# Level differences of a gated recurrence: from VectorE to GpSimd

## The chip, the cores and the metric

The kernel runs on one core of a Trainium2 chip. The metric is the device time of one execution in microseconds. The engines are named as in the profile: PE is TensorE, DVE is VectorE, ACT is ScalarE, POOL is GpSimd, SP is SyncE.

## The reference

One inference step of a two-layer hybrid decoder for a prompt of 16 + 512 tokens and 8 sample tokens. Each layer has a combined input projection, sparse attention (an indexer picks the keys), a gated linear recurrence (HGRN2, 4 heads with key and value width 128), merge gates, an output projection and a SwiGLU feed-forward part. The part that matters here is the recurrence's chunk:

```python
def gla_chunk(S0, q, k, v, logf):
    b = jnp.cumsum(logf, axis=1)
    diff = b[:, :, None] - b[:, None, :]
    decay = jnp.exp(jnp.where(causal[None, :, :, None, None], diff, -jnp.inf))
    scores = jnp.einsum('bthk,bshk,btshk->bths', q, k, decay)
    o = jnp.einsum('bths,bshv->bthv', scores, v) + jnp.einsum('bthk,bhkv->bthv', q * jnp.exp(b), S0)
    ...
```

The decay between a query t and a key s is exp(b[t] - b[s]) for each of 128 channels. It can't be factored over a whole chunk without very large exponents.

## The kernel before

The layer is kept transposed, with channels on the 128 partitions and the 536 tokens along the free dimension. Weight tiles come in as f32 (raw), ACT makes a rounded copy (w_hi, `split`), POOL makes the rest (w_lo, `rest`, line 655), and PE multiplies with both. This goes on through projections, gates, merge, output and feed-forward parts, in numbered units; UP + n are the 16 units of the merge, the first two of which are split before the stage described now.

**The stage.** Between the gates and the merge stands a stage without projections: 17 blocks of attention, and inside them the recurrence. The kernel works on chunks of 128 tokens. Within a chunk the decay is taken apart in seven levels (lev 0 to 6) with half lengths 64, 32, 16, 8, 4, 2, 1: in each block of 2·hs tokens, the late half holds queries and the early half keys, and both are measured from the last token of the early half (mid). Each level needs, for each half:

- a difference, X = b - mid (late half) or X = mid - b (early half), on DVE (`level_diff`, lines 2304 and 2306), 128 x 1024 or 128 x 1056 elements;
- an exponential in place on ACT (`level_exp`, line 1588);
- a product with the query or the key in place on DVE (`level_product`, lines 2313 and 2315);
- then two PE tiles of 16 matmuls (`level(lev, hp)`, line 1170), one for each pair of heads, and for each a masked copy of the scores on DVE (`level_scores`, line 2285).

b lies in B[:, 4:8], the queries in B[:, 0:4], the keys in K. There are three buffers, X0, X1 and X2; level lev uses X[lev % 3], so level lev can't be written before PE has read level lev - 3. The PE tile of (level, lev, hp) also waits for the copy of the tile before it.

**The order.** It is written out by hand. Each engine runs the blocks 0 to 19 and hangs steps of the recurrence ahead of, amid or behind the block's attention steps. For DVE: the masked scores of the block (`att_scores`, line 2389), the steps of DVE_AHEAD, the reciprocal of the softmax sums (line 2398), the steps of DVE_BEHIND. For PE: PE_AHEAD, the keys of the block to come (`qk`), the transposes of this block's probabilities (`turn`, line 760), PE_AMID, the values (`pv`, line 1118), PE_BEHIND. For ACT: the exponentials of the block (line 1648), the copy of the last block's output, ACT_AHEAD, the scaling by the reciprocal (line 1656), the copy of the turned probabilities (line 1662), ACT_BEHIND. An engine takes its instructions strictly in order; each waits for counts of semaphores. Block 3 is a wide one: it takes the last 16 queries of all heads.

So a difference that stands ahead of the reciprocal of its block in DVE's order delays that reciprocal; one behind it delays what follows.

**POOL in the stage.** After the last gate unit POOL clears Atail (line 738), makes w_lo of UP and UP + 1 and then waits for the split of UP + 2, which ACT makes after the stage. It has no work in the stage.

Of the kernel before, what the change touches and what calls it, by code (L numbers as in the profile page):

```python
# [76 lines left out]
def build(nc, t, out):  # L77
# [7 lines left out]
    ACT, ALU, AX = mybir.ActivationFunctionType, mybir.AluOpType, mybir.AxisListType  # L85
    ds = bass.ds

    P = 128
# [3 lines left out]
    TP = NP + META  # L92
# [13 lines left out]
    HALVES = [64, 32, 16, 8, 4, 2, 1]  # L106
# [4 lines left out]
    UA, UB, UC, UP, UO = 0, 16, 32, 48, 64  # L111
# [34 lines left out]
    for c in range(5):  # L146
# [4 lines left out]
    TAILS = [7, 3, 4, 5, 6]  # L151
# [17 lines left out]
                  10: [("exp", 5, 1)], 11: [("exp", 6, 1), ("key_exp", 0)], 12: [("key_exp", 2), ("key_exp", 3)],  # L169
                  13: ["query_exp"], 14: [("decayed", 0)], 15: [("decayed", 1)], 16: [("decayed", 2)], 17: [("decayed", 3)],  # L170
                  18: [("decayed", 4)], 19: [("rec_sample", 2), ("rec_sample", 3)]}
    DVE_AHEAD = {0: ["keys"], 1: [("scan", 1)], 2: [("scan", 3), ("diff", 0, 0)], 3: [("diff", 1, 0)],
                 4: [("tail", 7), ("diff", 1, 1)], 5: [("scores", 0, 1), ("diff", 2, 1)], 6: [("diff", 3, 0)],
                 7: [("scores", 1, 1), ("diff", 3, 1)], 8: [("scores", 2, 1), ("diff", 4, 1)], 9: [("diff", 5, 0)],
                 10: [("tail", 3), ("scores", 3, 1), ("diff", 5, 1)], 11: [("tail", 4), ("scores", 4, 1), ("diff", 6, 1)],
                 13: [("tail", 5), ("scores", 5, 1)],
                 14: [("tail", 6), ("scores", 6, 1), ("decayed_queries", 0), ("decayed_queries", 1)]}
    DVE_BEHIND = {0: [("scan", 0)], 1: [("scan", 2), ("diagonal", 0)], 2: [("diff", 0, 1), ("diagonal", 1)],
                  3: [("product", 0, 0), ("product", 0, 1)], 4: [("diff", 2, 0), ("scores", 0, 0)],
                  5: [("product", 1, 0), ("product", 1, 1)], 6: [("product", 2, 0), ("product", 2, 1), ("scores", 1, 0)],  # L180
                  7: [("diff", 4, 0), ("scores", 2, 0)], 8: [("product", 3, 0), ("product", 3, 1)],
                  9: [("product", 4, 0), ("product", 4, 1), ("scores", 3, 0)], 10: [("diff", 6, 0), ("scores", 4, 0)],
                  11: [("product", 5, 0), ("product", 5, 1)], 12: [("product", 6, 0), ("product", 6, 1), ("scores", 5, 0)],
                  13: [("decayed_keys", 0), ("decayed_keys", 1), ("scores", 6, 0)], 14: [("v_blk", 0)],
                  15: [("state", 0), ("sample_state", 0), ("v_blk", 1)], 16: [("state", 1), ("sample_state", 1), ("v_blk", 2)],
# [11 lines left out]
    with ctx:  # L197
# [62 lines left out]
        def place(name, shape, offset, dt=f32):  # L260

            n = 1
            for d in shape[1:]:
                n *= d
            n *= 1 if dt == u8 else 4
            assert offset + n <= size, (name, offset + n, size)
            return nc.alloc_sbuf_tensor_at(name, shape, dt, offset=base + offset)
# [5 lines left out]
        B = place("proj_rec", [P, 16, T], PB0)  # L273
# [34 lines left out]
        def place_n(name, shape, offset):  # L308

            return nc.alloc_sbuf_tensor_at(name, shape, f32, offset=base_n + offset)  # L310
# [5 lines left out]
        K = place_n("K", [P, 4, T], KT * TB + 16 * TP)  # L316
        X = [X0, X1, X2]
# [74 lines left out]
        def wait(eng, name, L, per, n):  # L392

            eng.wait_ge(S[name], L * per + n)

        def hold(eng):

            eng.sem_inc(S["held"], 1)
# [15 lines left out]
        def rec_tile(name):  # L414

            n = REC[name]
            return work[1][:, :] if rec_full(n) else work[1][:, 512 * (n % 2):512 * (n % 2) + 512]

        def wait_rec_filled(eng, L, name):
            eng.wait_ge(rec_filled[REC[name] % 2], L * REC_ODD[REC[name] % 2] + REC[name] // 2 + 1)  # L420
            return rec_tile(name)
# [18 lines left out]
        def sample_tile(h):  # L440

            return work[0][:, 512 * (h // 3) + 128:512 * (h // 3) + 136]

        class Order:

# [201 lines left out]
        def _(pool):  # L647
            pool.wait_ge(S["par_ready"], 1)
            for L in range(DEPTH):
                def rest(u, slot, kt):  # L650


                    s = slot % 2
                    pool.wait_ge(hi_done, L * UNITS + u + 5)
                    pool.tensor_tensor(w_lo[s][:, 0:kt, :], raw[slot][:, 0:kt, :], w_hi[s][:, 0:kt, :].bitcast(f32),  # L655
                                       ALU.subtract).then_inc(lo_done, 1)
# [79 lines left out]
                wait_unit(pool, L, UC + 15)  # L736
                hold(pool)
                pool.memset(Atail[:, :, :], 0.0).then_inc(S["scores_cleared"], 1)
                with pool.Fori(0, 4) as g:
                    for i in range(4):  # L740
                        rest(UP + g * 4 + i, i, 4)
                with pool.Fori(0, 2) as g:
# [1021 lines left out]
        def _(vec):  # L1764
            TT, TS, STT = vec.tensor_tensor, vec.tensor_scalar, vec.scalar_tensor_tensor
# [59 lines left out]
            for L in range(DEPTH):  # L1825
# [115 lines left out]
                for p0 in (0, 64):  # L1941
                    s = p0 // 64

                    for side in range(2):
                        src = (A if side == s else swapped)[p0:p0 + 64]
                        src = src[:, s:4:2, TP:T] if side == s else src[:, s:4:2, :]
# [65 lines left out]
                for j in range(1, 5):  # L2012
                    n, w = TILES[j][1], min(512, WIDTH[j])
# [18 lines left out]
                    tail = sc[0:n, SC_AT[j] + r0:SC_AT[j] + WIDTH[j]]  # L2032
# [255 lines left out]
                        ps[:, :].rearrange("p (m b t) -> p m b t", m=8, t=2 * hs)[:, :, :, hs:])\  # L2288
                        .then_inc(rec_drained[REC[("level", lev, hp)] % 2], 1)

                def level_views(lev):

                    hs, w = HALVES[lev], (512 if HALVES[lev] >= 16 else TP)
                    return [src[:, :, 0:w].rearrange("p h (b c) -> p h b c", c=2 * hs)
                            for src in (X[lev % 3], B[:, 4:8, :], B[:, 0:4, :], K)] + [hs, w]

                def level_diff(lev, half):

                    xv, bv, qv, kv, hs, w = level_views(lev)
                    if lev == 0 and half == 0:  # L2300
                        wait(vec, "decay_sum", L, 20, 20)
                    mid = bv[:, :, :, hs - 1:hs].broadcast_to((P, 4, w // (2 * hs), hs))
                    if half == 0:
                        TT(xv[:, :, :, hs:], bv[:, :, :, hs:], mid, ALU.subtract).then_inc(S["lev_diff"], 1)
                    else:
                        TT(xv[:, :, :, 0:hs], mid, bv[:, :, :, 0:hs], ALU.subtract).then_inc(S["lev_diff"], 1)

                def level_product(lev, half):

                    xv, bv, qv, kv, hs, w = level_views(lev)  # L2310
# [41 lines left out]
                def sample_state(c):  # L2352

                    vec.wait_ge(S[f"s0_landed{c % 2}"], L * 32 + 16 * (c // 2) + 16)
                    for half in range(2):
                        wait(vec, "rank_filled", L, 8, 2 * c + half + 1)
                        ps = rank_tile(half)
                        for m in range(4):
# [1 line left out]
                            STT(s0[:, c % 2, b, :], s0[:, c % 2, b, :], B[:, 4 + c, TP + b:TP + b + 1],  # L2360
                                ps[:, m * P:(m + 1) * P], ALU.mult, ALU.add).then_inc(S["s0_ready"], 1)

                rec_step = {"scan": scan, "diagonal": diagonal, "diff": level_diff, "product": level_product,
                            "scores": level_scores, "tail": tail_scores,
                            "decayed_keys": decayed_keys, "decayed_queries": decayed_queries, "v_blk": make_v_blk, "state": state_step, "sample_state": sample_state}
                rec_once = {"keys": make_keys}
# [1 line left out]
                def rec_steps(steps):  # L2368

                    for step in steps:  # L2370
                        if isinstance(step, tuple):
                            rec_step[step[0]](*step[1:])
                        else:
                            rec_once[step]()
# [17 lines left out]
                for block in range(STEPS):  # L2392
                    if block < BLOCKS:
                        att_scores(block)
                    rec_steps(DVE_AHEAD.get(block, ()))
                    if block < BLOCKS:
                        wait(vec, "exps", L, 2 * BLOCKS, 2 * block + 2)
                        vec.reciprocal(row_st[:, :, 3], row_st[:, :, 2]).then_inc(S["recips"], 1)
                    rec_steps(DVE_BEHIND.get(block, ()))
                for n in range(4):  # L2400
# [144 lines left out]
```

## Time and profile before

| | |
|---|---|
| median of 3 runs (lowest to highest) | 2236.66 us (2236.39 to 2238.34) |
| profiled execution | 2234.92 us |
| its span, first to last instruction | 2233.1 us |
| PE busy | 2043.2 us, 91% |
| DVE busy | 1199.4 us, 54% |
| ACT busy | 787.5 us, 35% |
| POOL busy | 761.4 us, 34% |
| mean granted PE clock, share of full speed | 0.945 |
| all level differences, both layers | 28 on DVE, 34.5 us |

Busy time is the time in which an engine runs instructions; an engine that isn't on the chain which sets the end can be idle at no cost. In the timelines, the first number is the start from the span's beginning, the second the time from start to end, and the square bracket says how long the engine had been idle and what ended that. An instruction's time includes what it waits for inside the engine.

### The profile page before, as it was taken

The page shows a single profiled execution, that of the slowest core. Times are in us where ns is not written, and L with a number is a line of the kernel's source. Part 1 is how long each engine was busy: PE and PEld are TensorE (multiplying, and loading weights), DVE is VectorE, ACT ScalarE, POOL GpSimd, SP SyncE. Part 2 cuts the span into 40 slices and gives each one's busy share as a digit, 9 for nine tenths or more (in the row PEclk, how much of TensorE's full clock was granted, in tenths as well). Part 3 has the DMA queues.
Part 4 walks back from the last instruction along what each step waited for, and adds up shares of the span by engine and source line. Part 5 has one row for each costly group of instructions (what it writes and reads, how often), then busy time and mean ns, then how long its engine had stood idle before and what let it go on. Part 6 is the DMA issues. An engine that isn't in the chain of part 4 may idle for free. (4 is left out here: it accounts for less than half of the span.)

```text
span 2233.1 us, 40190 instructions
## 1 busy us (share of the span) xinstructions
PE 2043.2 (91%) x15630; PEld 1936.6 (87%) x15630; DVE 1199.4 (54%) x2159; ACT 787.5 (35%) x1215; POOL 761.4 (34%) x414
## 2 busy tenths in 40 slices
PE   3998899887898999999999899998888899999998
PEld 2987799866698999999999889996767899999998
DVE  3387677666455543045346786885654564412533
ACT  3243222366233432222323342234642343322223
POOL 0642248200034433434355223650001443334433
PEclk9999999878799999999999999997897999999999
DMA  5312236101332232332241322531033322223322
GB/s 128 107 58 76 58 101 178 57 27 44 113 89 85 85 91 65 98 94 74 72 147 51 95 58 72 153 116 41 1 97 96 99 85 86 83 74 100 89 63 79
DMA packets 309368, 189.08 MB, mean 85 GB/s; under 512 B 15904, under 2 KB 295552, under 8 KB 308224
## 3 DMA queue, kind: packets, MB, share of 16 engines
q1 hardware_dynamic: 299616, 160.51, 25.3%
q0 software_dynamic: 4224, 16.78, 2.2%
q10 hardware_dynamic: 5408, 10.16, 1.3%
q8 instruction: 79, 1.29, 0.2%
q14 instruction: 41, 0.34, 0.1%
HBM read 167.47 MB, written 18.10 MB: 83 GB/s over the span
## 5 line engine op out<-in xcount | busy, mean ns | idle before, releaser
L655 POOL TENSOR_TENSOR w_lo<-raw,w_hi 128x1024 fp32r<-128x1024 f32 (+3 forms) x290 | 630.4, 2175 | 1349.5 <-ACT w_hi L1391 1349.1
L797 PE MATMUL acc<-normed,w_hi 128*128 128x268 f32 x5696 | 961.8, 291 | 18.3 <-POOL w_lo L655 16.9
L797 PEld LDWEIGHTS acc<-normed,w_hi 128*128 128x128 f32 x5696 | 806.8, 191 | 41.4 <-issue 21.0
L1391 ACT ACTIVATE w_hi<-raw 128x1024 fp32r<-128x1024 f32 (+1 forms) x290 | 293.5, 1013 | 976.3 <-PE acc L797 976.3
L797 PE MATMUL acc<-normed,w_lo 128*128 128x268 f32 x2848 | 587.8, 288 | 0.0
L797 PEld LDWEIGHTS acc<-normed,w_lo 128*128 128x128 f32 x2848 | 448.7, 190 | 0.0
L797 PE MATMUL acc<-hidden,w_hi 128*128 128x268 f32 x1408 | 237.8, 292 | 15.6 <-DVE hidden L2488 15.6
L797 PEld LDWEIGHTS acc<-hidden,w_hi 128*128 128x128 f32 x1408 | 202.7, 194 | 16.4 <-issue 16.4
L797 PE MATMUL acc<-hidden,w_lo 128*128 128x268 f32 x704 | 146.5, 290 | 0.0
L2488 DVE TENSOR_TENSOR hidden<-act_f,hidden 128x536 f32 x44 | 92.8, 2109 | 51.2 <-ACT hidden L1735 51.2
L2481 DVE TENSOR_TENSOR silu<-silu,rnorm 128x536 f32<-128x536 f32 x44 | 83.5, 1898 | 59.3 <-ACT silu L1732 59.3
L797 PEld LDWEIGHTS acc<-hidden,w_lo 128*128 128x128 f32 x704 | 112.4, 193 | 0.0
L797 PE MATMUL acc<-merged,w_hi 128*128 128x268 f32 x512 | 88.1, 296 | 13.9 <-DVE merged L2442 13.9
L2463 DVE TENSOR_TENSOR x<-acc,x 128x536 f32<-128x536 f32 x32 | 22.9, 717 | 133.3 <-PE acc L797 133.3
L797 PEld LDWEIGHTS acc<-merged,w_hi 128*128 128x128 f32 x512 | 75.1, 197 | 14.3 <-issue 14.3
L2498 DVE TENSOR_TENSOR x<-acc,x 128x536 f32 x16 | 11.5, 717 | 138.8 <-PE acc L797 138.8
L2478 DVE TENSOR_TENSOR silu<-acc,rnorm 128x536 f32<-128x536 f32 x44 | 31.5, 717 | 84.5 <-PE acc L797 83.8
L2484 DVE TENSOR_TENSOR act_f<-acc,silu 128x536 f32<-128x536 f32 x44 | 31.5, 717 | 79.9 <-PE acc L797 79.7
L1170 PE MATMUL work<-X 128*128 128x128 f32 x448 | 67.3, 313 | 5.4 <-issue 5.1
L1170 PEld LDWEIGHTS work<-X 128*128 128x128 f32 x448 | 63.0, 225 | 8.9 <-issue 8.6
L1381 ACT ACTIVATE relu<-work 128x256 f32<-128x256 f32 (+4 forms) x66 | 31.6, 504 | 85.9 <-PE work L936 68.1
L760 PEld LDWEIGHTS work<-cst,E 128*128 128x128 f32 x160 | 20.6, 161 | 43.8 <-issue 43.6
(327 smaller groups left out, 2876.2 us busy)
## 6 DMA issues: line engine op xcount, KB each, us to landing
raw<-in_w_in_dram SPq DMA_DIRECT2D x90, 512.0 KB
raw<-in_w_gu_dram SPq DMA_DIRECT2D x88, 512.0 KB
raw<-in_w_down_dram SPq DMA_DIRECT2D x32, 384.0 KB
raw<-in_w_down_dram SPq DMA_DIRECT2D x32, 320.0 KB
gate_scratch<-gate_out ACTq DMA_DIRECT2D x32, 268.0 KB
normed<-gate_scratch SPq DMA_DIRECT2D x4, 2144.0 KB, 8.1
raw<-in_w_o_dram SPq DMA_DIRECT2D x16, 512.0 KB
raw<-in_w_pa_dram SPq DMA_DIRECT2D x16, 256.0 KB
```

The costliest lines, as they stand in the source:

```text
L655: pool.tensor_tensor(w_lo[s][:, 0:kt, :], raw[slot][:, 0:kt, :], w_hi[s][:, 0:kt, :].bitcast(f32), ALU.subtract).then_inc(lo_done, 1)
L760: return pe.transpose(dst, src, ident[0:k, 0:k])
L797: mm = pe.matmul(acc[o][:, half, 0:HT], w[s][:, k, :], mov[:, part, k0 + k, half * HT:(half + 1) * HT], start=start and n == 0, stop=stop ...
L1170: mm = pe.matmul(ps[:, m * P:(m + 1) * P], at[:, h, c * P:(c + 1) * P], at[:, h, c * P:(c + 1) * P], start=True, stop=True)
L1381: act.activation(dst, ps if src is None else src, func, **kw).then_inc(drained[slot_of(item)], 1)
L1391: act.activation(w_hi[slot % 2][:, 0:kt, :], raw[slot][:, 0:kt, :], ACT.Copy).then_inc(hi_done, 1)
L2463: TT(halves(x[:, k, :]), acc[i][:, :, 0:HT], halves(x[:, k, :]), ALU.add).then_inc(taken[i], 1)
L2478: TT(halves(silu[:, :]), acc[0][:, :, 0:HT], halves(rnorm[:, :]), ALU.mult).then_inc(taken[0], 1)
L2481: TT(silu[:, :], silu[:, :], rnorm[:, :], ALU.mult).then_inc(S["up_scaled"], 1)
L2484: TT(halves(act_f[:, :]), acc[1][:, :, 0:HT], halves(silu[:, :]), ALU.mult).then_inc(taken[1], 1)
L2488: TT(hidden[:, 1, ds(g, 1), :].rearrange("p a t -> p (a t)"), act_f[:, :], hidden[:, 0, ds(g, 1), :].rearrange("p a t -> p (a t)").bitcast ...
L2498: TT(xk, acc[i][:, :, 0:HT], xk, ALU.add).then_inc(taken[i], 1)
```

## The change

The differences move to POOL. `level_diff` and its 14 places in the DVE order are removed. POOL, after it has made w_lo of UP and UP + 1, runs all 14 differences of the layer in the order of the levels, and only then the rest of the merge's w_lo. Level 0 waits for the scans (decay_sum), levels 3 to 6 wait for PE to have filled (level, lev - 3, 1), level 6 also for the tail of level 3. The exponentials wait for the same counts as before.

```diff
-    DVE_AHEAD = {0: ["keys"], 1: [("scan", 1)], 2: [("scan", 3), ("diff", 0, 0)], 3: [("diff", 1, 0)],
-                 4: [("tail", 7), ("diff", 1, 1)], 5: [("scores", 0, 1), ("diff", 2, 1)], 6: [("diff", 3, 0)],
-                 7: [("scores", 1, 1), ("diff", 3, 1)], 8: [("scores", 2, 1), ("diff", 4, 1)], 9: [("diff", 5, 0)],
-                 10: [("tail", 3), ("scores", 3, 1), ("diff", 5, 1)], 11: [("tail", 4), ("scores", 4, 1), ("diff", 6, 1)],
+    DVE_AHEAD = {0: ["keys"], 1: [("scan", 1)], 2: [("scan", 3)], 3: [],
+                 4: [("tail", 7)], 5: [("scores", 0, 1)], 6: [],
+                 7: [("scores", 1, 1)], 8: [("scores", 2, 1)], 9: [],
+                 10: [("tail", 3), ("scores", 3, 1)], 11: [("tail", 4), ("scores", 4, 1)],
...
-                with pool.Fori(0, 4) as g:
+                rest(UP, 0, 4)
+                rest(UP + 1, 1, 4)
+                for lev in range(7):
+                    xv, bv, qv, kv, hs, w = level_views(lev)
+                    mid = bv[:, :, :, hs - 1:hs].broadcast_to((P, 4, w // (2 * hs), hs))
+                    if lev == 0:
+                        wait(pool, "decay_sum", L, 20, 20)
+                    if lev >= 3:
+                        wait_rec_filled(pool, L, ("level", lev - 3, 1))
+                    if lev == 6:
+                        wait(pool, "tail_filled", L, 5, TAILS.index(3) + 1)
+                    hold(pool)
+                    pool.tensor_tensor(xv[:, :, :, hs:], bv[:, :, :, hs:], mid, ALU.subtract).then_inc(S["lev_diff"], 1)
+                    pool.tensor_tensor(xv[:, :, :, 0:hs], mid, bv[:, :, :, 0:hs], ALU.subtract).then_inc(S["lev_diff"], 1)
+                rest(UP + 2, 2, 4)
+                rest(UP + 3, 3, 4)
+                with pool.Fori(1, 4) as g:
                     for i in range(4):
                         rest(UP + g * 4 + i, i, 4)
```

DVE_BEHIND loses diff(0,1), diff(2,0), diff(4,0) and diff(6,0) from blocks 2, 4, 7 and 10 in the same way. `level_views` moves out so that both engines use it; nothing else changes.

## Rows read from the trace of the kernel before

**Rows 1.** Page, part 1: busy time, share, instructions of each engine.

```profile
PE 2043.2 (91%) x15630; PEld 1936.6 (87%) x15630; DVE 1199.4 (54%) x2159; ACT 787.5 (35%) x1215; POOL 761.4 (34%) x414
```

**Rows 2.** Groups by line: busy us, mean ns | idle before, releaser.

```profile
L2304 DVE TENSOR_TENSOR X<-proj_rec 128x1056 f32<-128x1056 f32 (+1 forms) x14 | 17.3, 1235 | 0.1
L2306 DVE TENSOR_TENSOR X<-proj_rec 128x1056 f32<-128x1056 f32 (+1 forms) x14 | 17.2, 1228 | 0.0
```

**Rows 3.** Instructions of line 655, POOL: min/median/max ns, first and last start.

```profile
L655 POOL TENSOR_TENSOR w_lo<-raw,w_hi x290: 1257/2391/2982, 45.3 to 2213.3; 128x1024 fp32r<-128x1024 f32 x97, 128x512 fp32r<-128x512 f32 x16, 128x768 fp32r<-128x768 f32 x16, 128x640 fp32r<-128x640 f32 x16
```

**Rows 4.** Timeline of POOL, 430 to 660 us.

```profile
442.22 2.49 POOL L655 TENSOR_TENSOR w_lo<-raw,w_hi 128x512 fp32r<-128x512 f32 x2
619.02 1.27 POOL L655 TENSOR_TENSOR w_lo<-raw,w_hi 128x512 fp32r<-128x512 f32 x1 [174.31 <-ACT w_hi L1391]
```

**Rows 5.** Timeline of DVE, blocks 2 and 3 of layer 0.

```profile
458.75 1.45 DVE L2258 TENSOR_TENSOR_SCAN proj_rec<-cst,log_f 128x128 f32<-128x128 f32 x5
...
461.37 0.16 DVE L2398 RECIPROCAL row_st<-row_st 128x2 f32<-128x2 f32 x1
...
466.49 1.21 DVE L2313 TENSOR_TENSOR X<-X,proj_rec 128x1024 f32<-128x1024 f32 x1
```

**Rows 6.** Timeline of DVE, block 5 of layer 0.

```profile
488.05 0.73 DVE L2285 COPY_PREDICATED Asc<-level_mask,work 128x512 f32<-128x512 uint8 x1 [1.46 <-PE work L1170]
...
489.80 0.16 DVE L2398 RECIPROCAL row_st<-row_st 128x2 f32<-128x2 f32 x1
...
491.00 1.22 DVE L2315 TENSOR_TENSOR X<-X,K 128x1024 f32<-128x1024 f32 x1
```

**Rows 7.** Timeline of PE, layer 0.

```profile
462.44 1.02 PE L760 MATMUL work<-cst,E 128*128 128x128 f32 x6 [0.34 <-ACT E L1656]
...
479.91 3.78 PE L1170 MATMUL work<-X 128*128 128x128 f32 x16
...
485.95 1.95 PE L1170 MATMUL work<-X 128*128 128x128 f32 x16
...
492.36 3.55 PE L1170 MATMUL work<-X 128*128 128x128 f32 x16 [0.18 <-DVE X L2315]
...
513.34 3.54 PE L1170 MATMUL work<-X 128*128 128x128 f32 x16
```

**Rows 8.** Timeline of ACT, block 2 of layer 0.

```profile
461.57 1.12 ACT L1656 ACTIVATE E<-E,row_st 128x384 f32<-128x384 f32 x2 [1.71 <-DVE row_st L2398]
```

**Rows 9.** Timeline of DVE in the merge of layer 1.

```profile
1755.87 0.72 DVE L2451 TENSOR_TENSOR mix<-mix,att_f 128x536 f32<-128x536 f32 x1
1756.50 2.88 DVE L2442 TENSOR_TENSOR merged<-mix,merged 128x536 fp32r<-128x536 f32 x1
```

**Rows 10.** Timeline of POOL, the same stretch.

```profile
1756.10 5.48 POOL L655 TENSOR_TENSOR w_lo<-raw,w_hi 128x1024 fp32r<-128x1024 f32 x2 [2.29 <-ACT w_hi L1391]
```

**Rows 11.** Instructions of lines 2481, 2478 and 2304: min/median/max ns.

```profile
L2481 DVE TENSOR_TENSOR silu<-silu,rnorm x44: 716/2356/2369, 742.1 to 2150.4; 128x536 f32<-128x536 f32 x44
L2478 DVE TENSOR_TENSOR silu<-acc,rnorm x44: 716/717/717, 740.5 to 2148.7; 128x536 f32<-128x536 f32 x44
L2304 DVE TENSOR_TENSOR X<-proj_rec x14: 1203/1240/1256, 460.2 to 1607.4; 128x1056 f32<-128x1056 f32 x8, 128x1024 f32<-128x1024 f32 x6
```

**Rows 12.** Windows: busy PE, PEld, DVE, ACT, POOL, then PEclk, DMA, GB/s.

```profile
488.00:492.00 4.00, 2.41 (x26) 1.49 (x24) 3.95 (x5) 3.18 (x10) 0.00 (x0) 1.00 0.00 0
492.00:496.00 4.00, 3.82 (x22) 3.44 (x18) 4.00 (x9) 2.98 (x10) 0.00 (x0) 0.57 0.00 0
```

**Rows 13.** Timeline of DVE: score copies of levels 2, 4 and 5.

```profile
506.00 0.73 DVE L2285 COPY_PREDICATED Asc<-level_mask,work 128x512 f32<-128x512 uint8 x1 [0.78 <-PE work L1170]
...
523.11 0.70 DVE L2285 COPY_PREDICATED Asc<-level_mask,work 128x512 f32<-128x512 uint8 x1
...
537.11 1.29 DVE L2285 COPY_PREDICATED Asc<-level_mask,work 128x512 f32<-128x512 uint8 x1
```

**Rows 14.** Timeline of PE, layer 1.

```profile
1577.85 3.58 PE L1170 MATMUL work<-X 128*128 128x128 f32 x16 [0.18 <-DVE X L2315]
```

More of the change, by code:

```diff
@@ L171, in build @@
                   18: [("decayed", 4)], 19: [("rec_sample", 2), ("rec_sample", 3)]}
-    DVE_AHEAD = {0: ["keys"], 1: [("scan", 1)], 2: [("scan", 3), ("diff", 0, 0)], 3: [("diff", 1, 0)],
-                 4: [("tail", 7), ("diff", 1, 1)], 5: [("scores", 0, 1), ("diff", 2, 1)], 6: [("diff", 3, 0)],
-                 7: [("scores", 1, 1), ("diff", 3, 1)], 8: [("scores", 2, 1), ("diff", 4, 1)], 9: [("diff", 5, 0)],
-                 10: [("tail", 3), ("scores", 3, 1), ("diff", 5, 1)], 11: [("tail", 4), ("scores", 4, 1), ("diff", 6, 1)],
+    DVE_AHEAD = {0: ["keys"], 1: [("scan", 1)], 2: [("scan", 3)], 3: [],
+                 4: [("tail", 7)], 5: [("scores", 0, 1)], 6: [],
+                 7: [("scores", 1, 1)], 8: [("scores", 2, 1)], 9: [],
+                 10: [("tail", 3), ("scores", 3, 1)], 11: [("tail", 4), ("scores", 4, 1)],
                  13: [("tail", 5), ("scores", 5, 1)],
                  14: [("tail", 6), ("scores", 6, 1), ("decayed_queries", 0), ("decayed_queries", 1)]}
-    DVE_BEHIND = {0: [("scan", 0)], 1: [("scan", 2), ("diagonal", 0)], 2: [("diff", 0, 1), ("diagonal", 1)],
-                  3: [("product", 0, 0), ("product", 0, 1)], 4: [("diff", 2, 0), ("scores", 0, 0)],
+    DVE_BEHIND = {0: [("scan", 0)], 1: [("scan", 2), ("diagonal", 0)], 2: [("diagonal", 1)],
+                  3: [("product", 0, 0), ("product", 0, 1)], 4: [("scores", 0, 0)],
                   5: [("product", 1, 0), ("product", 1, 1)], 6: [("product", 2, 0), ("product", 2, 1), ("scores", 1, 0)],
-                  7: [("diff", 4, 0), ("scores", 2, 0)], 8: [("product", 3, 0), ("product", 3, 1)],
-                  9: [("product", 4, 0), ("product", 4, 1), ("scores", 3, 0)], 10: [("diff", 6, 0), ("scores", 4, 0)],
+                  7: [("scores", 2, 0)], 8: [("product", 3, 0), ("product", 3, 1)],
+                  9: [("product", 4, 0), ("product", 4, 1), ("scores", 3, 0)], 10: [("scores", 4, 0)],
                   11: [("product", 5, 0), ("product", 5, 1)], 12: [("product", 6, 0), ("product", 6, 1), ("scores", 5, 0)],
@@ L442, in sample_tile, with level_views @@
             return work[0][:, 512 * (h // 3) + 128:512 * (h // 3) + 136]
+        def level_views(lev):
+            hs, w = HALVES[lev], (512 if HALVES[lev] >= 16 else TP)
+            return [src[:, :, 0:w].rearrange("p h (b c) -> p h b c", c=2 * hs)
+                    for src in (X[lev % 3], B[:, 4:8, :], B[:, 0:4, :], K)] + [hs, w]
         class Order:
@@ L2289, in level_scores @@
                         .then_inc(rec_drained[REC[("level", lev, hp)] % 2], 1)
[L2291 to L2306, printed above, removed]
                 def level_product(lev, half):
@@ L2361, in sample_state @@
                                 ps[:, m * P:(m + 1) * P], ALU.mult, ALU.add).then_inc(S["s0_ready"], 1)
-                rec_step = {"scan": scan, "diagonal": diagonal, "diff": level_diff, "product": level_product,
+                rec_step = {"scan": scan, "diagonal": diagonal, "product": level_product,
                             "scores": level_scores, "tail": tail_scores,
```

## The prediction

> **What bounds the kernel now.** I read the page first [rows 1]: PE is busy for 91% of the span, every other engine for little over half of it or less, so time is won or lost only where PE stands still or is made to. The groups by line come next [rows 2]: the 14 + 14 differences of both layers take 17.3 + 17.2 us of DVE, and nothing is put down as waiting for them. That 34.5 us is DVE time, not span; what counts is the stage in which they stand, attention with the recurrence, from 444 us (layer 0) and again 1085.5 us later (layer 1, same order, same durations: [rows 14] against the level row at 492.36 in [rows 7]). There I read the timelines of PE, DVE and ACT side by side, and ask at each PE gap which engine came last. All times below are those of layer 0.
>
> Two gaps have a difference behind them. At 462.44 PE waits 0.34 us for E [rows 7]: ACT had waited 1.71 us for the reciprocal of block 2 [rows 8], and that one stood behind diff(0,0), at 461.37, though the last scan ended at 460.20 [rows 5]. At 492.36 PE waits 0.18 us for the product of level 1 [rows 7], which stood behind diff(2,1) in block 5 [rows 6]. All other gaps of the stage's PE timeline end on ACT's exponentials, on PE's own previous tile, or on products and copies that no difference holds up.
>
> **The change part by part.** *DVE loses 14 instructions a layer* of 1.24 and 1.23 us [rows 2]. By the two gaps this is worth 0.34 us at block 2 (PE is busy with the keys of block 3 until 462.1, so the turn cannot start before that) and up to 0.18 us at block 5, no more: -0.5 us a layer.
>
> *GpSimd gains them.* No row has a GpSimd subtraction with a broadcast operand or with short runs. Its plain one takes 2.39 us for 128x1024 (the median of [rows 3], most of whose rows have that shape) and 1.245 us for 128x512 (two in 2.49, [rows 4]): 2.24 ns an element and 0.10 us fixed, so 2.46 us for 128x1056. Below that I see no reason for it to go. Above: the nearest rows for short runs are DVE's copies through the same views, 0.70 us at level 4 and 1.29 us at level 5, where runs have two elements [rows 13], a factor 1.84, which would be 4.5 us; against it, DVE's own differences, seven levels' first halves in one row, all take 1203 to 1256 ns [rows 11]. Levels 0 to 4 have runs of 4 to 64 and lie on the cheap side even there. I take 2.46 and keep 4.5 for levels 5 and 6 as the end.
>
> The Trainium skill (GPSIMD Engine Reference, Performance pitfalls for Q7 kernels) charges about half as much again for reads whose step is over 8 bytes; by it nothing is added here, as the innermost step is 4 bytes, and 8 at level 6.
>
> *GpSimd's queue.* It is empty from 444.71 to 619.02 [rows 4]; the subtractions for units UP+2 and UP+3, now queued behind the differences, wait for a split that ACT makes only at 619. So the queue itself delays nobody, and no DMA stands in it. The differences of levels 0, 1 and 2 run from 460.3 on, one after the other, far ahead of use; those of level lev >= 3 start when PE has finished (level, lev-3, 1).
>
> *The clash.* DVE's products read two SBUF tensors, and so do GpSimd's subtractions. Line 2481, two SBUF inputs, takes 716 ns alone but 2356 in the median; line 2478, one input in PSUM, 716 to 717 in all 44 [rows 11]. So two-input DVE work stands still while GpSimd subtracts. Who goes first when both queue up is seen at 1756 us [rows 9, 10]: GpSimd is issued at 1756.10, while line 2451 runs to 1756.59; line 2442 is issued right behind it on DVE at 1756.50, yet waits until GpSimd's first is through and ends at 1759.38; the two GpSimd operations need 5.48 us in place of 4.78. They take turns, one instruction each. The second ends at 1761.58, 2.20 us after DVE, its own 2.39 less 0.19; the first, likewise 2.20 after 1756.59, ends at 1758.79, and DVE 0.59 later, its own 0.72 less 0.13. So in turn a product of 1.23 us adds 1.10, a second difference 2.27.
>
> The Trainium skill (SBUF — State Buffer, Who interferes with whom) states such a lock on the port pair between a GpSimd operation that reads SBUF and a DVE one with two SBUF inputs, the second to issue blocked in full. By that rule the sum is the +5.8 us below; without it, -1.0 us. The rows bear the rule out; who goes next they alone show.
>
> *Where it bites.* (1) Level 0: product(0,0) could start at 466.1, while GpSimd is in diff(1,0) (465.05 to 467.45); by turns product(0,1) ends at 471.8 in place of 468.9 (466.49 and two products of 1.23). PE asks for it at 479.91 [rows 7], being held by the wide block 3: costs nothing; without that cover, 3 us. (2) Level 1, block 5: (level, 0, 1) ends near 487.9, and diff(3,0) starts with DVE's copy of it, 488.05 [rows 6], less the 0.33 won before: 487.72. Reciprocal and product(1,0) follow the copy 0.8 us later and find the port taken. diff(3,0), product(1,0), diff(3,1), product(1,1) in turn: 2.46 + 1.10 + 2.27 + 1.10 = 6.93 us, to 494.65. PE starts 0.14 us after a product (492.22 to 492.36), so at 494.8 in place of 492.36: **+2.4 us, the 0.33 us already counted**. Nothing later takes it back: turn(6), the exponentials of block 6 and the later blocks all come from this PE work. (3) Level 3, block 8: (level, 2, 1) is copied at 506.00 [rows 13]; 6.93 + 0.14 us later is 513.07, PE asks at 513.34 [rows 7]: free by 0.3 us, both ends moved alike. (4) Levels 2, 4, 5, 6: no difference runs when their products do (level 4's starts after level 2's products, level 6's ends before level 5's).
>
> *Clock.* In 488 to 492 us, where PE is busy 2.41 of 4.00 us, the granted clock is 1.00 (2.4 GHz), and in the 4 us after it 0.57 [rows 12]. 2.4 us more of waiting in front of the level keeps the lower level, 1.2 GHz, longer: PE then has about 1 us of work at half speed, 0.5 us a layer, an estimate; anything from -1 (the level itself, 3.55 us at 1.2 GHz, falls into a better stretch) to +2.
>
> *Sum.* 2.4 + 0.5 = 2.9 us a layer, 5.8 us. The profiled execution took 2234.92 us (span 2233.1), 1.74 us under the median of 2236.66: 2240.7 for it, **2242.5 us** against the median.
>
> **The rivals.** *DVE keeps the port for both products.* They stand back to back; if GpSimd gets in only after the second, product(1,1) ends at 487.72 + 2.46 + 1.10 + 1.23 = 492.5, PE starts at 492.64, +0.3 us a layer: 2237.3, no difference. Against it stands line 2442 in [rows 9], issued back to back and still second. *Not slower: no clash, or one too short to matter.* If GpSimd with a broadcast operand leaves DVE its second input, only the two gaps close: -1.0 us, 2235.7. It decides where product(1,1) ends before 492.2. For it: no row shows this form; against it: 2481 and 2442. *Dear short runs.* At 4.5 us for level 5, the four turns of (3) take 4.5 + 1.10 + 4.31 + 1.10 = 11.0 us from 506.00, to 517.0, and 0.14: 517.15 against 513.34, +3.8 us a layer more, 7.6 in all: 2250. Level 6 would still be ready for its exponentials. *Ahead by three in name only:* from level 3 on a difference starts later than its product of three levels before, so the lead is real for three levels alone; that is in the sum already.
>
> **How the numbers follow.** Turns at 2.46 us, the forecast: 0.57. Port kept: 0.15. No clash: 0.12. Dear short runs: 0.12. Something else, the clock above all: 0.04. The range of 2236 to 2250 leaves out part of the no-clash case and the ends of the clock; the likeliest case's own range is 2239 to 2246 (clock -1 to +2 a layer gives 2239.5 to 2245.5). The bound of 0.2%, about what a measurement of this kernel can tell from no change, is 4.5 us, 2241.1: a fifth of the forecast's weight lies under it. Slower: 0.46 + 0.12 + 0.02 = 0.60. Same: 0.11 + 0.15 + 0.08 = 0.34. Faster: 0.06 (a no-clash run with a lucky clock; the gaps alone do not reach 4.5 us).
>
> **What would show it.** Lines 2304 and 2306 gone from DVE, 28 new GpSimd rows of 2.4 to 2.5 us, those that wait for DVE about 3.4. Line 2315 and 2313 no longer 1.24 us throughout: at levels 0, 1 and 3 they last 2 to 3.6 us. PE's second gap grows from 0.18 to about 2.6 us in front of (level, 1, 0), and is put down to DVE X. The gap at 462.44 is gone. Wrong it would be if products stay at 1.24 us, if GpSimd needs 4 us at levels 5 and 6, or if the span differs by something outside 488 to 496 us.

## The result, and the profile after

The changed kernel takes 2242.66 us in the median of 18 runs, against 2235.86 us of the kernel before, likewise of 18 runs: a ratio of 1.0032, with a 95% interval of 1.0023 to 1.0040. By the ratio that is +7.1 us, 5 to 9; slower, by more than the 0.2% set in the prediction, and 0.2 us from the predicted 2242.5. The sum under that number is a different one from the predicted, though.

The profiled execution took 2238.86 us (span 2237.1). It is the fastest of the 18, and 3.9 us longer than the profiled execution of the kernel before, so what follows is read as pieces, not as the whole +7 us.

Page of the changed kernel, part 1, which answers to [rows 1]:

```profile
PE 2040.8 (91%) x15630; PEld 1934.3 (86%) x15630; DVE 1186.0 (53%) x2131; ACT 785.7 (35%) x1215; POOL 824.0 (37%) x442
```

28 instructions went from DVE to POOL. But DVE's busy time fell by 13.4 us only, not by the 34.5 us of [rows 2]. The groups by line of the changed kernel show where some of it came back:

```profile
L758 POOL TENSOR_TENSOR X<-proj_rec 128x1056 f32<-128x1056 f32 (+1 forms) x14 | 33.0, 2354 | 0.0
...
L757 POOL TENSOR_TENSOR X<-proj_rec 128x1056 f32<-128x1056 f32 (+1 forms) x14 | 30.8, 2201 | 96.6 <-PE work L1192 61.4 <-DVE proj_rec L2280 35.2
...
L2320 DVE TENSOR_TENSOR X<-X,K 128x1056 f32<-128x1056 f32 (+1 forms) x14 | 27.7, 1980 | 0.0
...
L2318 DVE TENSOR_TENSOR X<-X,proj_rec 128x1056 f32<-128x1056 f32 (+1 forms) x14 | 21.4, 1526 | 0.0
```

The 28 products (now lines 2318 and 2320) took 1.21 and 1.22 us in [rows 5, 6], about 34 us in all; now they take 49.1 us. The other products still take 1.2 us; the surplus sits in levels 0, 1 and 3. Block 5 of layer 0, on DVE (answers to [rows 6]):

```profile
489.97 0.74 DVE L2307 COPY_PREDICATED Asc<-level_mask,work 128x512 f32<-128x512 uint8 x1 [1.46 <-PE work L1192]
...
490.66 2.59 DVE L2318 TENSOR_TENSOR X<-X,proj_rec 128x1024 f32<-128x1024 f32 x1
493.18 2.96 DVE L2320 TENSOR_TENSOR X<-X,K 128x1024 f32<-128x1024 f32 x1
```

and on POOL:

```profile
490.00 2.17 POOL L757 TENSOR_TENSOR X<-proj_rec 128x1056 f32<-128x1056 f32 x1 [12.25 <-PE work L1192]
492.13 2.93 POOL L758 TENSOR_TENSOR X<-proj_rec 128x1056 f32<-128x1056 f32 x1
```

Read the ends (start plus time): diff(3,0) 492.17, product(1,0) 493.25, diff(3,1) 495.06, product(1,1) 496.14. They end one after the other, and each of the last three was begun well before the one ahead of it had ended. From the first start to the last end it is 6.14 us. PE waits for it (answers to [rows 7]):

```profile
466.02 0.88 PE L782 MATMUL work<-cst,E 128*128 128x128 f32 x6
...
496.29 3.55 PE L1192 MATMUL work<-X 128*128 128x128 f32 x16 [2.19 <-DVE X L2320]
...
517.25 3.54 PE L1192 MATMUL work<-X 128*128 128x128 f32 x16
```

The wait in front of (level, 1, 0) is 2.19 us in place of 0.18, and the same in layer 1. The wait of 0.34 us for turn(2), now at 466.02, is gone. In front of (level, 3, 0), at 517.25, there is none, though the product that it needs was held up too:

```profile
512.94 3.00 DVE L2320 TENSOR_TENSOR X<-X,K 128x1056 f32<-128x1056 f32 x1
```

One more place differs, which the prediction had not named: the start of the stage. Before PE may start the attention, DVE makes four small copies (`sel_swap`, 64 x 16, the first and last out of SBUF, the middle two out of PSUM) and then gate_out. In the kernel before, DVE, POOL and PE there:

```profile
442.18 0.17 DVE L2178 COPY proj_att<-sel_o 64x16 f32<-64x16 f32 x1
442.38 0.38 DVE L2178 COPY proj_att<-work 64x16 f32<-64x16 f32 x2
442.79 0.73 DVE L2178 COPY proj_att<-sel_o 64x16 f32<-64x16 f32 x1
```

```profile
442.03 0.14 POOL L738 MEMSET Atail<- 16x64 f32 x1 [12.38 <-PE acc L797]
```

```profile
444.95 0.55 PE L1084 MATMUL acc<-proj_att 64*128 64x128 f32 x1 [3.08 <-DVE gate_out L1846]
```

w_lo follows at 442.22 [rows 4], 0.04 us after DVE's first copy. In the changed kernel:

```profile
445.00 1.22 DVE L2200 COPY proj_att<-sel_o 64x16 f32<-64x16 f32 x1
446.25 0.37 DVE L2200 COPY proj_att<-work 64x16 f32<-64x16 f32 x2
446.66 0.79 DVE L2200 COPY proj_att<-sel_o 64x16 f32<-64x16 f32 x1
```

```profile
444.83 0.14 POOL L744 MEMSET Atail<- 16x64 f32 x1 [13.26 <-PE acc L819]
444.93 2.47 POOL L661 TENSOR_TENSOR w_lo<-raw,w_hi 128x512 fp32r<-128x512 f32 x2
```

```profile
448.88 0.55 PE L1106 MATMUL acc<-proj_att 64*128 64x128 f32 x1 [4.20 <-DVE gate_out L1868]
```

POOL's w_lo now starts 0.10 us after its memset's start instead of 0.19, and so 0.07 us ahead of the copy instead of 0.04 behind it. The copy lasts 1.22 us instead of 0.17, and PE's wait for gate_out grows from 3.08 to 4.20 us: +1.12 us in each layer. The diff takes the two w_lo of the merge's first units out of the loop that held them; with no loop to enter, POOL is that much earlier.

What the waits come to can be read off the two profiled executions, by cutting the stage at the same PE tiles. Each entry is the time from one tile's start to the next one's, in us, with the granted clock in brackets; the end of the stage is the second tile of squares behind it (line 1291 of the kernel before, at 617.94):

| part | before, layer 0 | changed, layer 0 | before, layer 1 | changed, layer 1 |
|---|---|---|---|---|
| PE's wait for gate_out, ahead of the stage | 3.08 | 4.20 | 3.08 | 4.20 |
| first tile to turn(2) | 17.49 (0.71) | 17.14 (0.71) | 17.57 (0.71) | 18.42 (0.66) |
| turn(2) to (level, 0, 1) | 23.51 (0.64) | 21.85 (0.69) | 23.50 (0.64) | 19.12 (0.82) |
| (level, 0, 1) to (level, 1, 0), with the wait | 6.41 (1.00) | 8.42 (1.00) | 6.42 (1.00) | 8.42 (1.00) |
| (level, 1, 0) to the end | 125.58 (0.82) | 125.55 (0.82) | 125.53 (0.82) | 129.00 (0.80) |
| whole stage | 172.99 (0.79) | 172.96 (0.80) | 173.02 (0.79) | 174.96 (0.80) |

The wait in front of (level, 1, 0) is there in both layers, 2.0 us more. But in layer 0 the stage is no longer for it: 0.35 us came from block 2, and between turn(2) and (level, 0, 1) PE gave back 1.66 us at a higher granted clock (its busy time there is 18.84 us instead of 20.61). In layer 1 more than that was given back ahead of the wait, and 3.5 us was lost behind it at a lower clock. So in this execution a wait's length is not what it adds to the time. Why the clock came out differently is open.

### The profile page after: what moved, and what is told of

The parts are those of the page before. It is cut to its first block and busy times, and to the rows that moved or that the text cites. A ratio compares the mean times of both kernels' runs of the same rounds, so it can differ in the third digit from the quotient of the medians.

```text
span 2237.1 us, 40192 instructions
## 1 busy us (share of the span) xinstructions
PE 2040.8 (91%) x15630; PEld 1934.3 (86%) x15630; DVE 1186.0 (53%) x2131; ACT 785.7 (35%) x1215; POOL 824.0 (37%) x442
## 5 line engine op out<-in xcount | busy, mean ns | idle before, releaser
L757 POOL TENSOR_TENSOR X<-proj_rec 128x1056 f32<-128x1056 f32 (+1 forms) x14 | 30.8, 2201 | 96.6 <-PE work L1192 61.4
```

Source lines behind the costliest of these rows:

```text
L757: pool.tensor_tensor(xv[:, :, :, hs:], bv[:, :, :, hs:], mid, ALU.subtract).then_inc(S["lev_diff"], 1)
```

## The experiments

Three theories at the outset. A: the loss is the turns in block 5 (2.0 us a layer) and the race for the copies (1.1 us a layer), less the 0.34 us won in block 2. B: it is PE's clock alone. C, D, E, F: the copies' delay is hidden; the turns only move to the next products if undone; they are spread over all levels; any POOL instruction takes the port, not only one that reads. Ratios are against the kernel before on the same chip.

**1. POOL waits for the copies.** Changed kernel with one line more, ahead of its first w_lo of the merge:

```diff
+                wait(pool, "att_ready", L, 4, 4)
```

> The changed kernel, with one wait more: GpSimd makes the first w_lo of the merge only when DVE's four small copies ahead of the stage (att_ready) are done. Theory A: the change has two costs a layer, 2.0 us of PE wait for the products of level 1 in block 5 and 1.1 us because the unrolled first subtraction reaches the SBUF port 0.1 us before DVE's first copy (1.22 us in place of 0.17). Here the first copy is 0.17 us again, the third too (0.79 to 0.17), PE's wait for gate_out falls from 4.20 to about 2.6 us, the wait in block 5 stays at 2.2 us: ratio to the kernel before about 1.0016, 2239.5 us. Rival B: the loss is the lower granted clock alone and no wait costs anything: ratio stays near 1.0032. Rival C: the copies' delay is hidden behind another wait: PE's wait for gate_out stays over 3.5 us.

1.0009 (1.0000 to 1.0017), somewhat better than expected. PE's wait for gate_out is 2.54 us; the one in front of (level, 1, 0) is still 2.19:

```profile
446.73 0.34 PE L1107 MATMUL acc<-proj_att 64*128 64x128 f32 x1 [2.54 <-DVE gate_out L1869]
...
494.30 3.35 PE L1193 MATMUL work<-X 128*128 128x128 f32 x16 [2.19 <-DVE X L2321]
```

So the race is part of the loss. C falls, and so does B, which would have left the ratio at 1.0032.

**2. Differences after the products that they met.** Changed kernel, levels 3 to 6:

```diff
                     if lev >= 3:
                         wait_rec_filled(pool, L, ("level", lev - 3, 1))
+                        wait(pool, "lev_ready", L, 14, 2 * lev - 2)
```

> The changed kernel, with one wait more: a difference of level lev >= 3 also waits until both products of level lev - 2 are done, so that it no longer stands between them. Theory A: in block 5 the products last 1.24 us each, PE's wait in front of (level, 1, 0) falls from 2.19 us to at most 0.1, the products of level 2 clash instead and that is hidden (PE asks for them some 3 us later): ratio to before 1.0010 to 1.0015, about 2238.5 us; the 1.1 us of the copies stays. Rival B (clock alone): ratio near 1.0032. Rival D: the clash only moves one block on and PE waits as long in front of (level, 2, 0): ratio near 1.003.

1.0008 (0.9999 to 1.0017). The stage still begins with 4.20 us of waiting; the wait in front of (level, 1, 0) is gone:

```profile
497.10 3.61 PE L1193 MATMUL work<-X 128*128 128x128 f32 x16
```

But product(2,0) now lasts 2.67 us, and from (level, 1, 0) to (level, 1, 1) it is 6.1 us instead of the 4.9 of the kernel before.

**3. Both.**

> The changed kernel with both waits. Theory A: both costs gone, the gain of 0.34 us at block 2, up to 0.18 at block 5 and some 0.5 us at the copies (third copy 0.17 in place of the 0.73 us of before) are left a layer: 2 us faster than before, ratio about 0.9991 (2234 us), within what can be told from no change. Rival B: ratio near 1.003, since the PE waits are not what costs.

1.0006 (0.9998 to 1.0015): missed, it should have been faster than before. The two savings did not add up. In part this is because the turns moved on by one level, much as rival D has it. DVE, POOL and PE in block 6:

```profile
493.52 2.65 DVE L2320 TENSOR_TENSOR X<-X,proj_rec 128x1024 f32<-128x1024 f32 x1
496.10 1.21 DVE L2322 TENSOR_TENSOR X<-X,K 128x1024 f32<-128x1024 f32 x1
497.23 0.71 DVE L2309 COPY_PREDICATED Asc<-level_mask,work 128x512 f32<-128x512 uint8 x1
```

```profile
491.00 2.18 POOL L759 TENSOR_TENSOR X<-proj_rec 128x1056 f32<-128x1056 f32 x1 [15.45 <-DVE X L2322]
493.14 1.95 POOL L760 TENSOR_TENSOR X<-proj_rec 128x1056 f32<-128x1056 f32 x1
```

```profile
498.04 3.63 PE L1194 MATMUL work<-X 128*128 128x128 f32 x16 [2.60 <-issue]
```

diff(3,0) now begins when product(1,1) ends, and diff(3,1) meets product(2,0), which takes 2.65 us. Behind it in DVE's order stands the score copy (line 2309), for which the next PE tile, (level, 1, 1), has to wait. The profile puts that gap down to issue, but the copy ends at 497.94 and PE starts at 498.04. From (level, 1, 0) to (level, 1, 1) it is 6.1 us here. Run 2 has that loss too, so it does not say why run 3 is no faster than run 2. Their traces differ in two places that cancel: PE's wait for gate_out is 2.53 us instead of 4.20, and the stage lasts 173.5 and 173.7 us instead of 171.8 and 172.2.

**4. The kernel before, POOL waiting for the copies.** The line of 1, in the kernel before, ahead of its loop.

> The kernel before, with only the wait of e1: GpSimd's first w_lo of the merge after DVE's four copies. Theory A: the third copy falls from 0.73 to 0.17 us, PE's wait for gate_out from 3.08 to about 2.5 us, 1.1 us over both layers: ratio 0.9995, not to be told from 1 by the time, but by the timeline. Rival C: PE's wait for gate_out stays at 3.08 us, since something else ends it.

0.9977 (0.9967 to 0.9987), 5.1 us faster, far more than expected. The last of the four copies takes 0.17 us in place of 0.73, and PE waits 2.54 us in place of 3.08:

```profile
442.59 0.17 DVE L2179 COPY proj_att<-sel_o 64x16 f32<-64x16 f32 x1
```

```profile
444.19 0.34 PE L1085 MATMUL acc<-proj_att 64*128 64x128 f32 x1 [2.54 <-DVE gate_out L1847]
```

That is 0.54 us a layer. What the rest is, 10 to 12 ask.

**5. Level 3's differences back on DVE**, at their old places; the other twelve stay on POOL.

```diff
-                 4: [("tail", 7)], 5: [("scores", 0, 1)], 6: [],
-                 7: [("scores", 1, 1)], 8: [("scores", 2, 1)], 9: [],
+                 4: [("tail", 7)], 5: [("scores", 0, 1)], 6: [("diff", 3, 0)],
+                 7: [("scores", 1, 1), ("diff", 3, 1)], 8: [("scores", 2, 1)], 9: [],
```

> The changed kernel, but the two differences of level 3 go back to DVE at their old places in blocks 6 and 7 (with a count of their own); the other six levels stay on GpSimd. Theory A: GpSimd has nothing to do in block 5, the products of level 1 last 1.24 us each and PE's wait in front of (level, 1, 0) falls from 2.19 us to at most 0.2; the 1.1 us of the copies ahead of the stage stays: ratio to before 1.0010 to 1.0015. If the loss were spread over all levels' differences (rival E), a seventh of it would go and the ratio stay at about 1.0028.

1.0002 (0.9993 to 1.0011): better than expected, with the stage start still at 4.20 us and no wait in front of (level, 1, 0):

```profile
495.11 3.68 PE L1192 MATMUL work<-X 128*128 128x128 f32 x16
```

So two of a layer's fourteen differences make the loss of block 5, and E, which expected 1.0028, falls.

**6. A write in place of level 3's subtraction.** Changed kernel; POOL writes zeros into the two halves of level 3 where it would subtract, so level 3's differences are left out.

```diff
+                    if lev == 3:
+                        pool.memset(xv[:, :, :, hs:], 0.0).then_inc(S["lev_diff"], 1)
+                        pool.memset(xv[:, :, :, 0:hs], 0.0).then_inc(S["lev_diff"], 1)
+                        continue
```

> The changed kernel, but GpSimd fills X with zeros at level 3 (it computes no difference there; the recurrence's scores of that level are left out in effect). It runs at the same place of the order and writes the same views, but reads nothing from SBUF. Theory A with a port that only GpSimd's reads share with DVE's second input: the products of level 1 last 1.24 us each and PE's wait in front of (level, 1, 0) falls below 0.2 us. Rival F, the port is taken by any GpSimd instruction, writes too: the first product waits for the rest of the first fill and the second for the second fill, about 1 us each, and PE waits 1 us or more.

One execution, 2232.03 us. POOL, DVE and PE in block 5:

```profile
489.92 0.98 POOL L758 MEMSET X<- 128x1056 f32 x1 [12.24 <-PE work L1196]
490.83 0.98 POOL L759 MEMSET X<- 128x1056 f32 x1
```

```profile
490.61 1.20 DVE L2322 TENSOR_TENSOR X<-X,proj_rec 128x1024 f32<-128x1024 f32 x1
491.73 1.22 DVE L2324 TENSOR_TENSOR X<-X,K 128x1024 f32<-128x1024 f32 x1
```

```profile
494.03 2.05 PE L1196 MATMUL work<-X 128*128 128x128 f32 x16
```

The instructions stand at the same place. The two together run beside the whole of the first product, which lasts 1.20 us; the second begins as they end. So an instruction on POOL that only writes does not stop DVE, as one that reads did, and rival F falls.

**7. Level 3 after level 2's products**, and POOL waiting for the copies. Changed kernel with the line of 1 and

```diff
+                    if lev == 3:
+                        wait(pool, "lev_ready", L, 14, 6)
```

> The changed kernel; GpSimd waits for the four copies at the stage start, and for the last product of level 2 before it begins level 3's differences (other levels as changed). Theory A (turns between DVE's products and GpSimd's subtractions, plus the race for the copies): all products of levels 1 to 3 take 1.24 us, no PE wait above 0.3 us in front of (level, 1, 0), (level, 1, 1) and (level, 3, 0); stage start 0.6 us earlier than before the change, block 2 0.34 us earlier: about -1 us a layer against the kernel before, ratio 0.9991, or down to 0.997 if the clock goes on to follow as it did with the copies first in the kernel before. Rival D (the clash only moves one block on again): level 3's products last over 2 us or come late, PE waits 1 us or more in front of (level, 3, 0) or a later level: ratio 1.0005 or more.

0.9980 (0.9969 to 0.9991). Block 6, DVE, POOL and PE:

```profile
493.17 1.21 DVE L2321 TENSOR_TENSOR X<-X,proj_rec 128x1024 f32<-128x1024 f32 x1
494.29 1.22 DVE L2323 TENSOR_TENSOR X<-X,K 128x1024 f32<-128x1024 f32 x1
```

```profile
495.68 2.18 POOL L760 TENSOR_TENSOR X<-proj_rec 128x1056 f32<-128x1056 f32 x1 [20.52 <-DVE X L2323]
```

```profile
496.24 2.02 PE L1195 MATMUL work<-X 128*128 128x128 f32 x16 [1.16 <-issue]
```

Both products are short, the difference starts in the gap behind them, and from (level, 1, 0) to (level, 1, 1) it is 4.65 us instead of the 6.1 of run 3. All 14 differences of a layer are on POOL here, and the loss is gone; run 1, with the same wait for the copies, has 1.0009. What moves time is when a difference runs, not on which engine.

**8. Level 3 on DVE, and POOL waiting for the copies** (5 with the line of 1).

> The changed kernel with level 3's two differences back on DVE, and GpSimd waiting for the four copies at the stage start. Theory A: neither of the two costs is left, the 0.34 us in block 2 is kept, the stage start is 0.6 us earlier: -1 us a layer, ratio 0.9991, down to 0.997 with the clock. If the copies' race were not what the stage start cost, it would stay where level 3 on DVE alone was, 1.0002.

0.9979 (0.9970 to 0.9987). With 5 (1.0002) the line of 1 is worth 0.23% here.

**9. The kernel before, first pass of the loop unrolled.** No difference moves.

```diff
-                with pool.Fori(0, 4) as g:
+                for i in range(4):
+                    rest(UP + i, i, 4)
+                with pool.Fori(1, 4) as g:
```

> The kernel before, with nothing changed but that GpSimd's first four subtractions of the stage stand ahead of the loop instead of being its first pass; all differences stay on DVE. Theory A: the first subtraction follows the memset by 0.10 us instead of 0.19, DVE's first copy finds the port taken and lasts 1.2 us, PE's wait for gate_out grows from 3.08 to 4.2 us: +1.1 to 1.3 us a layer, ratio 1.0011; no wait in front of (level, 1, 0). Rival: the race is decided by something else in the change, the copies stay at 0.17 and 0.73 us and the ratio is 1.0000.

1.0011 (0.9998 to 1.0024); the size agrees with the expectation, the interval reaches to no difference. The trace is clear (DVE, then PE):

```profile
444.73 1.22 DVE L2180 COPY proj_att<-sel_o 64x16 f32<-64x16 f32 x1
```

```profile
448.61 0.55 PE L1086 MATMUL acc<-proj_att 64*128 64x128 f32 x1 [4.20 <-DVE gate_out L1848]
```

With the loop's entry alone taken away, the copy takes 1.22 us and the wait is 4.20 us, as in the changed kernel.

**10. Run 4 again**, beside 7 to 9.

> The kernel before with the wait for the four copies once more, beside the others on one chip, as the best version so far. If the 6.6 us were a property of the kernel: ratio 0.997 to 0.998 again. If only the 0.7 us a layer that its trace shows at the stage start were, and the rest chance of that chip: 0.9992 to 0.9996.

0.9984 (0.9975 to 0.9994), on another chip: it is a property of the kernel.

**11 and 12. Run 4 with pure delay.** Three, or six, small copies out of PSUM on DVE, ahead of the four:

```diff
+                    for i in range(3):
+                        vec.tensor_copy(sel_s[:, 0:2, 8 * i:8 * i + 8], ps[:, 0:16].rearrange("p (a b) -> p a b", a=2))
```

> The kernel before with GpSimd waiting for the four copies, and three more copies of 128x16 out of PSUM on DVE ahead of them (into a buffer no longer read in that layer): about 3 x 0.19 = 0.57 us of pure delay a layer at the stage start, no contention; it undoes the 0.56 us by which the third copy became shorter, so PE begins the stage as late as in the kernel before. If the 5 to 7 us that the copies first gained were won by the earlier stage start (0.7 us a layer directly, the rest by the clock's half-speed stretches falling on other work): back to the kernel before, ratio 0.9995 to 1.0005. If the earlier start is worth only its 0.7 us a layer and the rest comes from something else that the wait changes (GpSimd's later subtractions): ratio 0.9985 or less.

> The same with six such copies, 1.14 us of delay a layer: the stage begins about 0.5 us later than in the kernel before, with no contention. By the stage's start alone: 1.0005 to 1.0010, near the kernel before with the loop unrolled (1.0011). If the gain of copies first came from something else than the start: 0.999 or less.

1.0003 (0.9994 to 1.0012) and 0.9998 (0.9987 to 1.0009). The delays came out smaller than meant: copies out of PSUM follow each other at about 0.1 us, and PE's wait is 2.78 and 3.02 us, 0.24 and 0.48 more than in run 4. Yet already the first gives back the whole gain. Side by side, all with every difference on DVE:

| kernel | PE's wait for gate_out | ratio |
|---|---|---|
| copies first (4, 10) | 2.53 to 2.54 us | 0.9977, 0.9984 |
| copies first, delay of 3 (11) | 2.78 us | 1.0003 |
| copies first, delay of 6 (12) | 3.02 us | 0.9998 |
| before | 3.08 us | 1 |
| before, first pass unrolled (9) | 4.20 us | 1.0011 |

0.24 us a layer, 0.5 us in all, cost 4 to 6 us; the next 0.24 nothing that is seen. The windows of the stage from PE's first tile to its end as cut above (columns as in [rows 12]), first run 4, layers 0 and 1:

```profile
444.19:617.69 173.50, 139.99 (x1001) 111.28 (x1001) 101.33 (x228) 88.68 (x220) 1.30 (x2) 0.79 0.21 65
1529.55:1699.77 170.22, 135.36 (x1000) 107.42 (x1000) 101.19 (x228) 88.62 (x220) 1.29 (x2) 0.82 0.21 66
```

then run 10:

```profile
446.64:616.69 170.05, 135.39 (x1000) 107.39 (x1000) 101.07 (x228) 88.71 (x220) 1.30 (x2) 0.82 0.21 66
1528.50:1698.69 170.19, 135.38 (x1000) 107.48 (x1000) 101.19 (x228) 88.58 (x220) 1.30 (x2) 0.82 0.21 66
```

and run 11:

```profile
444.53:617.91 173.38, 139.45 (x1001) 111.33 (x1001) 101.19 (x228) 88.46 (x220) 1.29 (x2) 0.79 0.21 65
1530.05:1703.26 173.21, 139.81 (x1000) 111.35 (x1000) 101.24 (x228) 88.48 (x220) 1.29 (x2) 0.79 0.21 65
```

In these six windows the same work takes 170 us at a mean granted clock of 0.82, or 173 us at 0.79; PE is busy for 135.4 us in the one case and 139.5 to 140.0 us in the other, with the same matmuls. Run 4's trace has one short stage, run 10's two, run 11's none. The kernel before takes 173.0 us in both layers. So in these traces most of the gain of "copies first" is 3 us a stage of PE's clock.

That a delay of a quarter of a microsecond at the stage's start takes the gain away is shown by the times. That the start alone decides between a short and a long stage is not: run 4 has one of each, both 2.5 us behind the same wait, its twelve executions lie between 2227.68 and 2236.60 us, and each kernel left one trace. Nor are there only two lengths: run 9's stages last 172.97 and 171.95 us (0.79 and 0.80), and over all traces, those with differences on POOL too, a stage lasts 169.2 to 175.0 us. Why is open.

## Why the prediction was right, and where it was not

**The clash by turns: right, 0.7 us too large.** Product(1,0) and product(1,1) went in turn with diff(3,0) and diff(3,1), in the predicted order. The chain took 6.14 us in place of 6.93. PE's wait grew by 2.01 us; the forecast's 2.4 us has the 0.33 us of block 2 already taken off, so what answers to it is 2.01 - 0.34 = 1.67. (The "about 2.6 us" of gap that the prediction looked for left this out: by its own sum, with PE there 0.33 us sooner, it would be 2.9.) The mis-sized term is the difference on GpSimd: estimated at 2.46 us from w_lo, it takes 1.95 us (median of the 28; 1.89 at the least). Both rivals on the port fall: DVE did not keep it for two products in a row, and a broadcast operand does not avoid the clash.

**Dear short runs: did not come.** At levels 5 and 6, where no product is in its way, a difference takes 1.95 us, as at the others; here level 6 with runs of one element:

```profile
524.08 1.95 POOL L757 TENSOR_TENSOR X<-proj_rec 128x1056 f32<-128x1056 f32 x1 [9.26 <-PE work L1192]
```

**Levels 0 and 3 hidden: right.** product(0,1) took 2.92 us and product(3,1) 3.00 us, and PE waited for neither; level 3 is free by 1.2 us instead of 0.3 (its product ends at 515.94, PE could start 0.14 us later and starts at 517.25).

**Gains: as predicted for block 2** (0.34 us a layer).

**GpSimd's queue: the step that failed.** "The queue itself delays nobody" held for what stands behind the differences, but the same edit also moved what stands ahead of them. The prediction says nothing of the two w_lo of UP and UP + 1, nor of PE's wait for gate_out just ahead of the stage; out of the loop those w_lo start 0.09 us earlier against the memset, win the race for the port against a 0.17 us copy, and make PE wait 1.12 us more a layer. Run 9 shows that on the kernel before; run 1, and run 8 against 5, show that the changed kernel loses time there. The prediction's own last test, a difference "outside 488 to 496 us", names it.

The Trainium skill (SBUF — State Buffer, Who interferes with whom) counts copies among the DVE instructions that can contend with GpSimd, in its two-port modes, and says that a DVE instruction with two SBUF inputs does not contend with a GpSimd one that only writes. Both agree with the runs: of the four copies the two from sel_o in SBUF were stopped and the two out of PSUM were not (0.37 us for both), and the memsets of run 6 stopped no product. The prediction had used the same section for two-input DVE work alone.

**The sum.** What was forecast: 2.4 + 0.5 a layer, 5.8 us. What the waits of the trace come to: 2.01 - 0.34 + 1.12 = 2.79 a layer, 5.6 us, before the clock; the profiled execution itself is 3.9 us longer, and the runs give 7.1 (5 to 9). So the 2242.5 was hit because a cost that was not seen filled the place of a clash that was taken too high and of a clock term that layer 0's trace does not show. That is luck.

**Clock: the step failed, and the term is not so small.** It was put at +0.5 us a layer, -1 to +2, since the longer wait was to leave PE more work at half speed behind it. In layer 0 of the profiled execution nothing of that is seen: from (level, 1, 0) to the end the clock is 0.82 in both kernels and the time 125.55 us against 125.58. What the clock did there stands ahead of the wait, 1.66 us given back; in layer 1 it gave back more ahead of it and took 3.5 us behind it. Runs 4, 10 and 11 show 3 us a stage from it, and it is PE's busy time that differs, not its waits. Nor do the waits of the experiments add up one by one: the wait for gate_out and the stage together come to 175.9 to 176.4 us in both layers of runs 1, 2 and 3, and to 176.1 in the kernel before, though run 2 waits 1.67 us longer for gate_out than 1 and 3 do. In the times, level 3 off POOL moves the ratio from 1.0032 to 1.0002 (6.7 us for 4.0 us of waits), the copies first from 1.0032 to 1.0009 (5.1 us for 1.66 us a layer, 3.3 us). The intervals leave nearly 3 us either way in such a difference, so that each saves more than its wait is not shown. That each of the two places costs time is.

**What the offload is worth by itself.** Runs 7 (all on POOL, well timed), 8 (two on DVE) and 10 (all on DVE), on one chip, each with the copies first: 0.9980, 0.9979, 0.9984. Where PE waits for no clash, taking 17 us a layer from DVE gains nothing that can be told from none, as the 0.34 us of block 2 would have it. The best version is any of these, some 4 to 5 us ahead of the kernel before by the ratios; the plain one is run 4, a single wait.

## What to carry to other kernels

Moving work to GpSimd moves a lock as well as work: for every reading GpSimd instruction, list what DVE does in its time, down to copies of 0.2 us, and whether PE waits for that. Look also at what stands just ahead of the moved instructions in the queue: an unrolled loop that makes a neighbour 0.1 us earlier can decide who goes first. And a small edit can move the time by several microseconds through the granted clock, as here; a pure delay at the same place helps to tell that from what the edit itself costs, and cutting a stage at the same tiles in both traces shows where the time went.

## What the runs showed of the hardware that was not expected

- A GpSimd f32 subtraction of 128x1056 with a broadcast operand takes 1.95 us, less than the 2.39 us of w_lo with 128x1024 (fp32r out) [rows 3]; at level 6, with runs of one element, it takes the same.
- A DVE copy of 64x16 from SBUF, 0.17 us alone, took 1.22 us behind a GpSimd subtraction that had started 0.07 us earlier.
- DVE and GpSimd take turns, one instruction each, even where DVE's two stand back to back and issue at once (490.66, 493.18 against 490.00, 492.13).
- The stage with the same work takes 170.05 to 173.50 us in the traces of kernels with all differences on DVE, at 0.82 to 0.79 of the full clock. In layer 1 of the changed kernel's trace pairs of 128x128 matmuls that take 0.39 us in the kernel before take 0.63 us for a while (1668.20 us, line 1253), and the stage is 1.9 us longer.
- Two us of waiting in the middle of the stage (layer 0) left its length as it was, 172.96 us against 172.99, since the work ahead of the wait ran at a higher granted clock.
